# RWKV inverse of a hybrid layer: crossed quadrants for the matrices, full transposes for the factors, K times V first in the chunk states

### What does this kernel compute?

```python
def step(state, inp):
    r_t, w_t, k_t, v_t, a_t, b_t = inp
    sa = jnp.einsum('bhvk,bhk->bhv', state, a_t)
    state = state * w_t[:, :, None, :] + sa[..., None] * b_t[:, :, None, :] + v_t[..., None] * k_t[:, :, None, :]
    return state, jnp.einsum('bhvk,bhk->bhv', state, r_t)
```

### Which lines change?

The matrices of the inverse stay in the same tiles, but `Da` and what goes with it are kept crossed: `Da` holds matrix n of half i at index 2n + i. `crossed` multiplies with the input's partition half by chunk and the output's by head parity i, the bank by chunk; `uncrossed` goes back. The factors' transposes DT1 to DT4 are made by `turned_crossed`: eight transposes of 128x128, four to a bank. The sum with the identity at level 5 moves from DT5 to X5. GT is written to both banks in turn. The states do all heads' K times V first and wait for U after that; U rows alternate between even and odd heads.

```diff
--- before.py
+++ after.py
@@ -993,6 +993,41 @@
                         mm = pe.matmul(ps[:, m * T:m * T + T], w[:, k, (2 * i + m) * P:(2 * i + m + 1) * P], YT[b][:, k, :], start=k == 0, stop=k == KW - 1)
                 mm.then_inc(sig("small_full"), 1)
 
+            def d_chunk(i, n, ch):
+
+                return Da[CH * ch:CH * ch + CH, 2 * n + i, :]
+
+            def crossed(name, lhs):
+
+                banks = [small(f"A {name} {ch}") for ch in range(2)]
+                for n in range(8):
+                    for i in range(2):
+                        for ch in range(2):
+                            mm = pe.matmul(banks[ch][CH * i:CH * i + CH, n * CH:n * CH + CH], chunk(lhs, 8 * i + n, ch), d_chunk(i, n, ch),
+                                           start=True, stop=True)
+                            if n == 7 and i == 1:
+                                mm.then_inc(sig("small_full"), 1)
+
+            def uncrossed(name, lhs, rhs):
+
+                banks = [small(f"A {name} {i}") for i in range(2)]
+                for n in range(8):
+                    for ch in range(2):
+                        for i in range(2):
+                            mm = pe.matmul(banks[i][CH * ch:CH * ch + CH, n * CH:n * CH + CH], chunk(lhs, 8 * ch + n, i), chunk(rhs, 8 * ch + n, i),
+                                           start=True, stop=True)
+                            if n == 7 and ch == 1:
+                                mm.then_inc(sig("small_full"), 1)
+
+            def turned_crossed(name):
+
+                pairs_ = Da.rearrange("p (n i) c -> p n (i c)", i=2)
+                for half in range(2):
+                    ps = small(f"A {name} {half}")
+                    for m in range(4):
+                        mm = pe.transpose(ps[:, m * P:m * P + P], pairs_[:, 4 * half + m, :], ident)
+                    mm.then_inc(sig("small_full"), 1)
+
             for i in range(TT):
                 pe.wait_ge(sig("NTm_early"), i + 1)
                 turned_bank("X0", NTm, i)
@@ -1007,11 +1042,18 @@
             for l in range(1, 5):
                 if l > 1:
                     pe.wait_ge(sig("NTm_ready"), l - 1)
-                for i in range(TT):
-                    if l == 1:
+                if l == 1:
+                    for i in range(TT):
                         pe.wait_ge(sig("NTm_early"), i + 3)
-                    copied(f"X0" if l == 1 else f"D{l - 1}", i)
-                    product(f"X{l}", NTm, Da, i)
+                        copied("X0", i)
+                        ps = small(f"A X1 {i}")
+                        for n in range(8):
+                            for ch in range(2):
+                                mm = pe.matmul(ps[CH * ch:CH * ch + CH, n * CH:n * CH + CH], chunk(NTm, 8 * i + n, ch), d_chunk(i, n, ch), start=True, stop=True)
+                        mm.then_inc(sig("small_full"), 1)
+                else:
+                    copied(f"D{l - 1}", 1)
+                    crossed(f"X{l}", NTm)
                 if l == 1:
                     merge_quarter("C", 0)
                 elif l == 2:
@@ -1020,11 +1062,13 @@
                     gate_quarter("G B 0", 2)
                 else:
                     gate_quarter("G B 1", 1)
-                for i in range(TT):
-                    copied(f"X{l}", i)
-                    if l > 1:
-                        copied(f"DT{l - 1}", i)
-                    product(f"D{l}", DTa, X, i)
+                if l == 1:
+                    for i in range(TT):
+                        copied("X1", i)
+                        product("D1", DTa, X, i)
+                else:
+                    copied(f"X{l}", 1)
+                    uncrossed(f"D{l}", DTa, X)
                 if l == 1:
                     merge_quarter("C", 1)
                 elif l == 2:
@@ -1033,9 +1077,8 @@
                     gate_quarter("G B 0", 3)
                 else:
                     gate_quarter("G B 1", 2)
-                for i in range(TT):
-                    copied(f"D{l}", i)
-                    turned_bank(f"DT{l}", Da, i)
+                copied(f"D{l}", 1)
+                turned_crossed(f"DT{l}")
                 if l == 1:
                     merge_quarter("C", 2)
                     pe.wait_ge(sig("table_loaded"), 48)
@@ -1048,15 +1091,12 @@
                     gate_quarter("G B 1", 3)
 
             pe.wait_ge(sig("NTm_ready"), 4)
-            for i in range(TT):
-                product("X5", NTm, Da, i)
+            crossed("X5", NTm)
             merge_quarter("B", 0)
             pairs("AkT", kA, kkA)
             merge_quarter("B", 1)
-            for i in range(TT):
-                copied("X5", i)
-                copied("DT4", i)
-                product("DT5", X, DTa, i)
+            copied("X5", 1)
+            uncrossed("DT5", X, DTa)
             merge_quarter("B", 2)
             pe.wait_ge(sig("A_tilde"), 4)
             pairs("RbT", bA, rA)
@@ -1071,13 +1111,14 @@
             merge_quarter("B", 3)
             pairs("RkT", kA, rA, (0,))
             copied("DT5", 1)
-            for ch in range(2):
-                ps = small(f"A GT {ch}")
-                for j in range(TT):
-                    for h in range(8):
-                        ho, lo = 64 * (h % 2), (4 * j + h // 2) * CH
-                        mm = pe.matmul(ps[ho:ho + 64, lo:lo + CH], At[CH * ch:CH * ch + CH, j, h * CH:h * CH + CH], chunk(DTa, mat(j, h), ch), start=True, stop=True)
-                mm.then_inc(sig("small_full"), 1)
+            banks = [small(f"A GT {ch}") for ch in range(2)]
+            for j in range(TT):
+                for h in range(8):
+                    ho, lo = 64 * (h % 2), (4 * j + h // 2) * CH
+                    for ch in range(2):
+                        mm = pe.matmul(banks[ch][ho:ho + 64, lo:lo + CH], At[CH * ch:CH * ch + CH, j, h * CH:h * CH + CH], chunk(DTa, mat(j, h), ch), start=True, stop=True)
+                        if j == 1 and h == 7:
+                            mm.then_inc(sig("small_full"), 1)
             pairs("RkT", kA, rA, (1,))
             for j in range(TT):
                 copied("W", j)
@@ -1091,24 +1132,24 @@
             def state(ch):
 
                 j, po = ch // 2, 64 * (ch % 2)
-                pe.wait_ge(sig("A_u"), ch + 1)
                 ps = small(f"A S {ch}")
+                for step, (lhs, rhs) in enumerate(((Kt, Vt), (Bt, Ut))):
+                    if step == 1:
+                        pe.wait_ge(sig("A_u"), ch + 1)
+                    for h in range(8):
+                        ho = 64 * (h % 2)
+                        mm = pe.matmul(ps[ho:ho + 64, (h // 2) * CH:(h // 2 + 1) * CH], lhs[po:po + 64, j, h * CH:h * CH + CH],
+                                       rhs[po:po + 64, j, h * CH:h * CH + CH], start=step == 0 and h < 2, stop=step == 1, skip_group_check=True)
+                mm.then_inc(sig("small_full"), 1)
+
+            def u_rows(ch):
+
+                po = 64 * (ch % 2)
+                pe.wait_ge(sig("A_state"), ch)
+                banks = [small(f"A U {ch} {odd}") for odd in range(2)]
                 for h in range(8):
                     ho = 64 * (h % 2)
-                    o = ps[ho:ho + 64, (h // 2) * CH:(h // 2 + 1) * CH]
-                    pe.matmul(o, Kt[po:po + 64, j, h * CH:h * CH + CH], Vt[po:po + 64, j, h * CH:h * CH + CH], start=True, stop=False)
-                    mm = pe.matmul(o, Bt[po:po + 64, j, h * CH:h * CH + CH], Ut[po:po + 64, j, h * CH:h * CH + CH], start=False, stop=True)
-                mm.then_inc(sig("small_full"), 1)
-
-            def u_rows(ch):
-
-                po = 64 * (ch % 2)
-                pe.wait_ge(sig("A_state"), ch)
-                for h in (0, 2, 4, 6, 1, 3, 5, 7):
-                    ho = 64 * (h % 2)
-                    if h < 2:
-                        ps = small(f"A U {ch} {h}")
-                    mm = pe.matmul(ps[po:po + 64, (h // 2) * CH:(h // 2 + 1) * CH], GT[ho:ho + 64, h // 2, ch * CH:ch * CH + CH],
+                    mm = pe.matmul(banks[h % 2][po:po + 64, (h // 2) * CH:(h // 2 + 1) * CH], GT[ho:ho + 64, h // 2, ch * CH:ch * CH + CH],
                                    S_all[ho:ho + 64, ch, (h // 2) * CH:(h // 2 + 1) * CH], start=True, stop=True)
                     if h > 5:
                         mm.then_inc(sig("small_full"), 1)
@@ -2144,6 +2185,8 @@
                 for i in tiles_:
                     do(TTn(dst[:, 8 * i:8 * i + 8, :], tiles(full(f"A {name} {i}"), CH), along(c(mask), 8), ALU.mult), "small_out")
 
+            Dv = Da.rearrange("p (n i) c -> p i n c", i=2)
+
             def level_mask(l):
                 return along(c("level64", l * CH, l * CH + CH), 8)
 
@@ -2155,7 +2198,7 @@
             for i in range(2):
                 do(TTn(bonusA[:, 2 * i:2 * i + 2, :], tiles(full(f"A bonus {i}")), vA[:, 2 * i:2 * i + 2, :], ALU.mult), "small_out")
             for i in range(TT):
```

(15 more changed lines are left out.)

### What does the profiler show before the change?

How to read it: one execution, slowest core, us unless ns; L and a number is a source line. 1 busy time by engine, 2 the same in 40 slices (tenths; PEclk the granted TensorE clock), 3 DMA queues, 4 the chain that set the end, 5 groups by cost and what they waited for, 6 DMA issues and landing times.

```text
span 1787.5 us, 23607 instructions
## 1 busy us (share of the span) xinstructions
PE 1740.3 (97%) x9997; PEld 1003.6 (56%) x9997; DVE 498.3 (28%) x976; ACT 261.0 (15%) x433; POOL 27.3 (2%) x39
## 2 busy tenths in 40 slices
PE   8999999999999999999999999999999989999998
PEld 7687888888753333333333333333333337778884
DVE  2452467534441111011111111112011130006603
ACT  0322114000111111110101010101010121002200
POOL 1000000110000000000000000000000000000000
PEclk9999999999999999999999999999999999999999
DMA  8473233363669999999999999999999985332341
GB/s 313 173 282 130 107 117 144 94 224 135 229 264 407 429 428 432 429 433 427 434 428 432 429 434 430 430 432 429 428 432 432 428 357 208 146 142 95 133 150 41
DMA packets 51649, 539.21 MB, mean 302 GB/s; under 512 B 4078, under 2 KB 12572, under 8 KB 29568
## 3 DMA queue, kind: packets, MB, share of 16 engines
q1 hardware_dynamic: 46272, 528.25, 71.5%
q10 hardware_dynamic: 3472, 4.85, 1.0%
q0 software_dynamic: 1840, 5.14, 0.9%
HBM read 532.46 MB, written 5.77 MB: 301 GB/s over the span
## 4 chain that ended last, share of the span: by engine, by line
PE 86%; DMA 10%; DVE 2%; ACT 1%; issue 1%; SPq 0%; DVEq 0%; ACTq 0%
PE small L1319 22%; PE proj L710 10%; DMA arena<-in_expert_w_gu 10%; PE small L1358 10%; PE proj L1401 6%; PE proj L914 5%; PE proj L1489 4%; PE proj L1296 3%; PE small L1270 3%; PE small L1306 2%; PE small L993 2%; PE small L731 2%; PE small L1551 2%; PE proj L720 2%; PE small L1419 2%; PE small L1183 2%
## 5 line engine op out<-in xcount | busy, mean ns | idle before, releaser
L1319 PE MATMUL small<-arena 128*64 128x512 f32 x2048 | 447.7, 593 | 13.5 <-DMA arena<-in_expert_w_gu 11.1
L1319 PEld LDWEIGHTS small<-arena 128*64 128x64 f32 x2048 | 149.7, 137 | 296.1 <-issue 274.4
L1358 PE MATMUL small<-arena 128*64 128x512 f32 x1024 | 226.8, 595 | 8.6 <-ACT arena L1751 8.1
L710 PE MATMUL proj<-arena 128*128 128x256 f32 x832 | 186.5, 385 | 0.0
L2397 DVE TENSOR_SCALAR arena<-small 128x512 f32<-128x512 f32 x32 | 22.1, 692 | 545.3 <-PE small L1326 545.3
L710 PEld LDWEIGHTS proj<-arena 128*128 128x128 f32 x832 | 159.4, 193 | 25.3 <-issue 3.0
L1358 PEld LDWEIGHTS small<-arena 128*64 128x64 f32 x1024 | 74.2, 137 | 139.2 <-issue 139.2
L1572 ACT ACTIVATE arena<-proj 128x512 f32<-128x512 f32 x95 | 55.8, 596 | 524.5 <-PE proj L710 149.7
L1401 PE MATMUL proj<-arena 128*128 128x256 f32 x512 | 111.1, 379 | 0.0
L1401 PEld LDWEIGHTS proj<-arena 128*128 128x128 f32 x512 | 97.2, 190 | 13.7 <-issue 0.5
L1747 ACT ACTIVATE arena<-arena 128x512 f32<-128x512 f32 x32 | 20.2, 630 | 497.4 <-DVE arena L2397 497.4
(11 more groups left out here) (444 smaller groups left out, 1556.6 us busy)
## 6 DMA issues: line engine op xcount, KB each, us to landing
arena<-in_expert_w_gu SPq DMA_DIRECT2D x58, 4096.0 KB, 19.1
arena<-in_expert_w_down SPq DMA_DIRECT2D x63, 2048.0 KB, 15.6
arena<-in_w_in_first SPq DMA_DIRECT2D x20, 2048.0 KB, 7.4
arena<-in_w_in SPq DMA_DIRECT2D x16, 2048.0 KB, 7.4
arena<-in_expert_w_gu SPq DMA_DIRECT2D x12, 2048.0 KB, 11.2
arena<-in_w_ada SPq DMA_DIRECT2D x6, 2048.0 KB, 9.3
arena<-in_w_branch SPq DMA_DIRECT2D x4, 2048.0 KB, 9.0
arena<-in_w_out SPq DMA_DIRECT2D x4, 2048.0 KB, 8.5
```

Of the source, the lines that this page charges most:

```text
L710: mm = pe.matmul(ps[:, m * T:m * T + T], w[:, k, (2 * b + m) * P:(2 * b + m + 1) * P], XT[:, k, :], start=k == 0, stop=k == KD - 1)
L1319: mm = pe.matmul(bank[CAP * half:CAP * half + CAP, :], XG[:, k % 4, k // 4, :], w[:, k % 4, n * D + half * W:n * D + half * W + W], start= ...
L1358: mm = pe.matmul(y_bank[CAP * half:CAP * half + CAP, :], HM[:, m, u, :], w[:, m, half * W:half * W + W], start=u == 0 and m == 0, stop=u = ...
```

### What were the times without the change?

| | |
|---|---|
| median of the runs | 1791.39 us |
| the three runs | 1790.44, 1791.39, 1792.98 us |
| span of the profiled execution, first to last instruction | 1787.5 us |
| mean granted TensorE clock | 0.996 |
| TensorE matmul busy | 97% of the span |
| VectorE, ScalarE busy | 28%, 15% |
| read from HBM | 532.46 MB |

### What was expected?

TensorE's own instruction queue was taken to bound the changed stage. Savings of 7.4 (products), 4.4 (transposes), 0.7 (GT) and 0.6 us (U rows) sum to 13.1: 1791.4 to 1778.3 us, range 1774.5 to 1784.0.

### What happened to the run time?

New time over old: 0.9946, so faster.

The changed kernel takes 1780.99 us (median of four runs, 1779.71 to 1782.32), against 1790.96 us before (median of four, 1790.44 to 1792.98): 10.0 us less, a ratio of 0.9946 with an interval of 0.9934 to 0.9958. The forecast was 13.1 us less, 1778.3 us, in a range of 1774.5 to 1784.0. The sign and the range held; 3 us of the gain are missing in the time, and 3.8 us in the stage itself, by which I mean the stretch of TensorE's work from the first product of level 1 (X1) to the merge of branch A.

What follows compares the result with a forecast made beforehand.

Steps and rivals of the forecast that it cites:

- Products: In the inverse, eight pairs of banks go from 2.01 to 1.09 us each over four quadrants, saving 7.4 us.
- (a): Rival: an issue pace, not the fullest quadrant, limits 64x64 passes; 7.5 us saved, 1783.9 us; chance 0.06.
- second price: Small matmul starts at least about 25 ns apart: 64 passes take 1.6 us, 1782.5 us in all.
- Transposes: DT1 to DT4 in the inverse, 2.01 us each, become eight full transposes at 0.90 us, saving 4.4 us.
- GT, states, U rows: After the inverse: GT over four quadrants saves 0.7 us, reordered states nothing, alternating U rows 0.6 us.
- VectorE, GpSimd: In the stage, stepped VectorE operations (692 ns taken) and GpSimd's level masks stay covered and cost nothing.
- Rival (c): VectorE's stepped additions and copies in the inverse are slow enough to make TensorE wait; 1795 us, chance 0.03.
- Sum: Savings of 7.4, 4.4, 0.7 and 0.6 us make 13.1 us off the whole time.
- line on DMA: No transfer changes; weight loads wait for TensorE's earlier use, so they come earlier by as much as TensorE does.
- sign of being wrong: A granted clock below 1.00 in the changed stage would break the sum.
- Reaching the end: The expert loop's weight stream starts when TensorE frees buffers, so it moves earlier with the stage, some 13 us.
- (b): Rival: waits for expert weights in the first expert steps swallow all 13.1 us; 1791.4 us, chance 0.04.

Runs made afterwards that it cites:

- late_load: The changed kernel with the load of the branch A merge weights held until U0 is complete; 1779.54 us, ratio to the kernel before 0.9935.
- tail_only: The kernel before with only GT, the states and the U rows in their new form; 1790.58 us against 1790.23.
- shift192: The changed kernel with 48 tiny matmuls (192 instructions) put in at the start of TensorE's program; 1784.15 us.
- again: The changed kernel, unaltered, run for a second trace; 1780.64 us.
- before_late: The kernel before with the merge weights' load and GpSimd's two layer norm row loads held back; 1790.75 us against 1790.53.
- before192: The kernel before with 48 tiny matmuls put in at the start of TensorE's program; 1796.04 us.
- turn64: The changed kernel with DT1 to DT4 turned by 32 matmuls of 64x64 each instead of eight 128x128 transposes; 1780.17 us.
- inverse_only: The changed kernel with GT, the states and the U rows in their old form; 1780.39 us.
- shift64: The changed kernel with 16 tiny matmuls (64 instructions) put in at the start of TensorE's program; 1782.57 us.
- halves: The changed kernel with crossed and uncrossed products done one row half of the array after the other; 1785.39 us, ratio 0.9974.

### Why was the prediction right, and what it missed?

*Products.* Right: 1.09 us a pair, 7.4 us. The rival of a pace of issue (a) is dead, as 64 passes start within 1.09 us. (Its second price, 1782.5 us by a floor of 25 ns, was also summed wrongly: it left GT its full 0.7 us, where 1.70 down to 1.6 leaves 0.1, so about 1783.1.)

*Transposes.* Under-sized, beyond the bound of 4.6 us that I gave them. A level takes 13.81 us in place of 16.98 (345.10 to 362.09 before): 3.17 less, of which 1.84 is products. The transposes thus give 1.33 a level, 5.3 us, where I had 4.4. The eight take 0.87 us where I took 0.90; what I left out is that the quarter in front and the one behind are also 0.1 us shorter each (3.56 and 3.55 us for 3.65), as no change of shape stands beside them.

*GT, states, U rows.* RkT 0 to the gate quarter is 4.76 us in late_load against 5.57: 0.8, forecast 0.7. Two U rows at 0.28 each, the middle one with its state and Y rows 3.57 down to 3.23, and about 0.05 for each of the other states: 1.0, forecast 0.6. Together 1.8, as tail_only shows.

*VectorE, GpSimd.* Right: no wait of TensorE on VectorE in the stage but the old 1.6 us ahead of the merge, and the stepped operations take what the plain ones did. Additions to D and copies of DT in the changed kernel (busy us, mean ns):

```profile
L2226 DVE TENSOR_TENSOR arena<-small,arena 128x512 f32<-128x512 f32 x8 | 5.5, 692 | 7.9 <-PE small L1017 7.6
...
L2230 DVE COPY arena<-small 128x512 f32<-128x512 f32 x8 | 5.5, 691 | 7.7 <-PE small L1028 7.6
```

Rival (c) falls with them.

*Sum.* Without gaps 7.4 + 5.3 + 1.8 = 14.5 us, which is what shift192 shows (14.49). The step that failed is the sentence that nothing but TensorE's own instructions has a length on this path. Their delivery has one too. In the first trace D4 lost 0.96 us, U0 2.53 (7.29 - 4.76) and the slow quarter 1.69: 5.2, and 124.53 + 5.18 = 129.71 against the 129.70 measured. The same sum gives again (0.68, 2.77, 3.02) and late_load (0.43) to the digit, 131.00 and 124.96. My line on DMA looked at the loads' start and need and not at what else uses those engines. The sign of being wrong that I had named, a granted clock below 1.00 in the stage, came true.

*The range.* That the time lies in it is partly luck. My own bounds on the savings, 11.3 to 14.6 us, gave 1776.8 to 1780.1 us; 1780.99 is outside them, and the 9.3 us of the stage are too. It is inside 1784.0 only because I had widened the range for (a), which did not happen. Two errors also work against each other: 1.4 us of savings that I did not count, and 5.2 us of late instructions.

*Reaching the end.* (b) did not happen: the stage's gain of 8.62 us at the merge (466.38 - 457.76, the trace of after having begun 0.70 late) is still 8.60 at 1275.15, where 1283.75 stood before. Then 1.7 us go: the 64 passes that start there take 15.58 us for 13.88, at the lower level of the clock in part, though TensorE is busy for 39.41 of the 40 us around:

```profile
1260.00:1300.00 40.00, 39.41 (x174) 14.08 (x172) 7.74 (x21) 5.13 (x9) 0.00 (x0) 0.96 1.01 432
```

That is not the change's doing alone: the traces of before_late (1286.5 to 1289.8) and before192 (1287.2 to 1294.0) have a granted clock of 0.50 in the same part of the loop, and those of again and turn64 have 1.00 there. The spans differ by 7.0 us, the medians by 10.0. In every run with both on record the time is 1.8 us above the span, so the profiled execution of before, 1787.5, stands for an estimated 1789.3 us, faster than the four timed ones, while that of after, 1782.32 us, was the slowest of its four: that makes up the 3 us.

### What carries over to other kernels?

Small matmuls gain from all four quadrants at once (64 passes in 1.09 us, against 1.84 to 2.01 with two at a time): alternate over all four, here with a bank for each row half, and turn pairs of 64x64 matrices by one 128x128 transpose. Then count the instructions, not only the microseconds: a run that uses up a 16 KB block in less time than one takes to arrive, worst beside a bulk load, gives part of the gain back as "issue" inside a group. Holding the load back removed the gap of U0, and moving the block's end by 192 instructions removed both. A quarter in the block is not always enough: the 128 records up to the gap of D4 hold one and took an estimated 5.5 us (X4's start at 372.10 to the gap). A change of TensorE's instruction count upstream can move or cure such a gap, as 64 and 192 instructions did, so measure a change of TensorE's code by the stage, and look for gaps that moved.

### What did the runs show of the hardware that was not expected?

Instructions arrive in 16384-byte packets, and a gap moves by 32 records for 64 instructions inserted ahead. The gaps of D4 and U0 in the changed kernel are 633 records apart, 1266 instructions without the waits between them, close to five blocks of 256 (1280). TensorE works through 64 records, 128 instructions, in 1.09 us, so a block of 256 lasts some 2.2 us in the densest code; RkT 0, GT, RkT 1 and U0 are 384 in 4.76. With idle DMA engines q8's packet moved 2.2 us after RkT 0's start, and U0 ran through; with the merge weights under way it moved 4.7 us after it, and U0 stood still for 2.2 to 2.5 us in four traces (1.73 in inverse_only). After the packet's end another 1.3 to 1.5 us pass until TensorE goes on, in all eleven gaps. That each block is asked for when the one before it is used up would fit the places seen, but the asking was not observed: the traces show when a packet moves, not when it was requested.

The Trainium skill, Runtime: NRT & Kernel Launch, section "Instruction fetch mechanics", says that code is refilled in blocks of 16 KiB, 256 instructions, fetched by the engine's own DMA queue while the current one runs, and that this is mostly hidden because instructions are dispatched more slowly than they are brought. The traces agree with the block size (16384 bytes a packet, and the 633 records) and disagree on the hiding, by up to 2.5 us at a block.

After a gap of 1.72 to 2.47 us the granted clock fell to its lower level (1.2 GHz) in after, again, turn64 and shift64, which cost 1.7 to 3.0 us on the quarter behind (5.34 to 6.67 us in place of 3.65). In halves a gap of 2.49 us and in inverse_only one of 1.73 us had no such sequel, and what decides it these runs do not show. So a gap of some 2 us can cost about double its own length.
